# RWKV recurrence on TensorE: inversion in 32x32 diagonal blocks, and the keys, values and score blocks of a pair's heads in exchanged quadrants

## The diff under test

The inverse is built for the two 32x32 diagonal halves of each 64x64 matrix, kept compact (16 pair-chunks x 32 columns, the lower and the upper half on their own partitions), in levels 1 to 4, with products of 32x32 in four diagonal quadrants. A last step, `join_halves`, makes the corner block from both halves and the full matrix. The transposed keys, the values and the score blocks with keys change the place of a pair's two heads, so that their products use the two off-diagonal quadrants of the array, and in the scan `parts` issues a product that uses these in turn with one that uses the diagonal ones. In the scan the order of the products changes with it. Each part of the diff is cut to its core.

```diff
-                  ("lmask", 12 * CH), ("reset", T), ("win", 2 * 3 * P), ("before", P),
-                  ("cap", CAP), ("eye64", CH), ("e8", NE), ("tie", NE), ("places", 3 * NE), ("skip", NE), ("turn", NE),
+                  ("lmask", 10 * HB), ("reset", T), ("win", 2 * 3 * P), ("before", P),
+                  ("cap", CAP), ("eye32", HB), ("half", 2), ("e8", NE), ("tie", NE), ("places", 3 * NE), ("skip", NE), ("turn", NE),
                   ("resid", 2 * P)]:
...
     lm = []
+    j, i = (p % HB)[:, None], np.arange(HB)[None, :]
     for d in range(2):
-        for lev in range(6):
+        for lev in range(5):
             s = 1 << lev
             pair = j // (2 * s) == i // (2 * s)
             lo, hi = (j, i) if d == 0 else (i, j)
             lm.append(pair & (lo // s % 2 == 0) & (hi // s % 2 == 1))
     put("lmask", np.concatenate(lm, 1))
+    put("eye32", j == i)
+    put("half", np.stack([p % CH < HB, p % CH >= HB], 1))
...
-        rw_X, rw_XT = area(17184, 16, CH), area(18208, 16, CH)
-        rw_P = rw_cin.rearrange("p a b -> p (a b)").rearrange("p (m c) -> p m c", m=16)
-        rw_CT = rw_cex.rearrange("p a b -> p (a b)").rearrange("p (m c) -> p m c", m=16)
+        rw_X, rw_XB, rw_XT = area(17184, 16, HB), area(17696, 16, HB), area(18208, 16, CH)
+        rw_P, rw_CB, rw_CT = area(4352, 16, HB), area(4864, 16, HB), area(5376, 16, HB)
...
-                            last = mm(b[h:h + 64, ch * 64:(ch + 1) * 64], rw_sh[h:h + 64, 4 + q, ch * CH:(ch + 1) * CH],
+                            last = mm(b[64 - h:128 - h, ch * 64:(ch + 1) * 64],
+                                      rw_sh[h:h + 64, 4 + q, ch * CH:(ch + 1) * CH],
...
-                    for cp in range(2):
-                        b = open_bank(("rwM", L, dp, cp), "rw_M")
-                        for c in range(2):
-                            ch = 2 * cp + c
-                            for k, src in enumerate((rw_BT, rw_KT)):
-                                for h in (0, 64):
-                                    last = mm(b[h:h + 64, (2 * c + k) * P:(2 * c + k + 1) * P],
-                                              src[h:h + 64, dp, ch * CH:(ch + 1) * CH],
-                                              rw_AR[h:h + 64, dp, ch, :, :].rearrange("p a b -> p (a b)"),
-                                              start=True, stop=True)
-                        fill(last)
+                    b = [open_bank(("rwM", L, dp, k), "rw_M") for k in range(2)]
+                    for ch in range(NCH):
+                        for k, src in enumerate((rw_BT, rw_KT)):
+                            for h in (0, 64):
+                                to = 64 - h if k else h
+                                last = mm(b[k][to:to + 64, ch * P:(ch + 1) * P], src[h:h + 64, dp, ch * CH:(ch + 1) * CH],
+                                          rw_AR[h:h + 64, dp, ch, :, :].rearrange("p a b -> p (a b)"),
+                                          start=True, stop=True)
+                            if ch == NCH - 1:
+                                fill(last)
 
...
+                    if lev == 5:
+                        join_halves(L)
+                        continue
                     for d in range(2):
-                        n = 12 * L + 2 * lev + d
-                        pe.wait_ge(S["rw_CT"], n + 1)
+                        pe.wait_ge(S["rw_CT"], 10 * L + 2 * lev + d + 1)
                         pe.wait_ge(S["rw_X"], 10 * L + 2 * (lev - 1) + d + 1)
                         b = open_bank(("rwP", L, lev, d), "rw_P")
                         for m in range(8):
-                            for h in (0, 64):
-                                last = mm(b[h:h + 64, m * 64:(m + 1) * 64], rw_CT[h:h + 64, 8 * d + m, :],
-                                          rw_X[h:h + 64, 8 * d + m, :], start=True, stop=True)
+                            for r in range(0, P, HB):
+                                last = mm(b[r:r + HB, m * HB:(m + 1) * HB], rw_CT[r:r + HB, 8 * d + m, :],
+                                          rw_X[r:r + HB, 8 * d + m, :], start=True, stop=True)
                         fill(last)
                     for d in range(2):
-                        n = 12 * L + 2 * lev + d
-                        pe.wait_ge(S["rw_P"], n - 2 * L - 1)
-                        pe.wait_ge(S["rw_XT"], n - 1)
-                        b = open_bank(("rwQT", L, lev, d), "rw_XT", n + 1)
+                        pe.wait_ge(S["rw_P"], 9 * L + 2 * (lev - 1) + d + 1)
+                        pe.wait_ge(S["rw_XT"], 12 * L + 2 * (lev - 1) + d + 1)
+                        b = open_bank(("rwQT", L, lev, d), "rw_XT", 12 * L + 2 * lev + d + 1)
                         for m in range(8):
-                            for h in (0, 64):
-                                last = mm(b[h:h + 64, m * 64:(m + 1) * 64], rw_P[h:h + 64, 8 * d + m, :],
-                                          rw_XT[h:h + 64, 8 * d + m, :], start=True, stop=True)
+                            for r in range(0, P, HB):
+                                last = mm(b[r:r + HB, m * HB:(m + 1) * HB], rw_P[r:r + HB, 8 * d + m, :],
+                                          rw_XB[r:r + HB, 8 * d + m, :], start=True, stop=True)
                         fill(last)
                 pe.wait_ge(S["rw_tok"], 8 * (L + 1))
                 pe.wait_ge(S["rw_XT"], 12 * (L + 1))
 
                 lanes = lambda s: [(dp, (s if dp < 2 else NCH - 1 - s), h) for dp in range(4) for h in (0, 64)]
 
-                def part(b, s, lhs, rhs, start=False, stop=False):
-
-                    for dp, ch, h in lanes(s):
-                        last = mm(b[h:h + 64, dp * 64:(dp + 1) * 64], lhs(dp, ch, h), rhs(dp, ch, h),
-                                  start=start and dp == 0, stop=stop, skip_group_check=True)
+                def parts(*works):
+
+                    for at in range(0, 8, 2):
+                        for b, s, lhs, rhs, start, stop in works:
+                            for dp, ch, h in lanes(s)[at:at + 2]:
+                                last = mm(b[h:h + 64, dp * 64:(dp + 1) * 64], lhs(dp, ch, h), rhs(dp, ch, h),
+                                          start=start and dp == 0, stop=stop, skip_group_check=True)
                     return last
 
-                V = lambda dp, ch, h: rw_Vt[h:h + 64, dp % 2, ch, :]
+                V = lambda dp, ch, h: rw_Vt[64 - h:128 - h, dp % 2, ch, :]
                 AR = lambda k: lambda dp, ch, h: rw_AR[h:h + 64, dp, ch, k, :]
-                MM = lambda k: lambda dp, ch, h: rw_MM[h:h + 64, dp, ch, k, :]
+                MM = lambda k: lambda dp, ch, h: rw_MM[64 - h:128 - h, dp, ch, k, :] if k > 1 else \
+                    rw_MM[h:h + 64, dp, ch, k, :]
                 XT = lambda dp, ch, h: rw_XT[h:h + 64, dp * 4 + ch, :]
                 lane = lambda a: lambda dp, ch, h: a[h:h + 64, dp, :]
-                chunk = lambda a: lambda dp, ch, h: a[h:h + 64, dp, ch, :]
-
-                z = open_bank(("rwZ", L, 0), "rw_Z")
-                part(z, 0, MM(2), V, start=True)
+                Bt = lambda dp, ch, h: rw_Bt[h:h + 64, dp, ch, :]
+                Kt = lambda dp, ch, h: rw_Kt[64 - h:128 - h, dp, ch, :]
+
+                z, y = open_bank(("rwZ", L, 0), "rw_Z"), open_bank(("rwY", L, 0), "rw_Y")
+                inc(parts((z, 0, MM(2), V, True, False), (y, 0, V, MM(3), True, False)), "rw_from_V")
+                pe.wait_ge(S["rw_from_V"], L + 1)
                 for s in range(NCH):
-                    state = lane(rw_S2[:, s % 2, :, :])
+                    more = s < NCH - 1
+                    state, U = lane(rw_S2[:, s % 2, :, :]), lane(rw_U)
+                    if more:
+                        b = open_bank(("rwS", L, s), "dve_freed", bank=6 + s % 2)
                     pe.wait_ge(S["rw_S"], NCH * L + s + 1)
-                    fill(part(z, s, AR(0), state, stop=True), ("rwZ", L, s))
-                    y = open_bank(("rwY", L, s), "rw_Y")
-                    part(y, s, state, AR(1), start=True)
-                    part(y, s, V, MM(3))
+                    k_state = [(b, s, Kt, V, True, False)] if more else []
+                    fill(parts(*k_state, (z, s, AR(0), state, False, True)), ("rwZ", L, s))
                     u = open_bank(("rwU", L, s), "rw_U")
+                    z_next = []
+                    if more:
+                        z = open_bank(("rwZ", L, s + 1), "rw_Z")
+                        z_next = [(z, s + 1, MM(2), V, True, False)]
                     pe.wait_ge(S["rw_Z"], NCH * L + s + 1)
-                    fill(part(u, s, XT, lane(rw_Z), start=True, stop=True), ("rwU", L, s))
-                    if s < NCH - 1:
-                        b = open_bank(("rwS", L, s), "dve_freed")
-                        part(b, s, chunk(rw_Kt), V, start=True)
+                    fill(parts(*z_next, (u, s, XT, lane(rw_Z), True, True)), ("rwU", L, s))
+                    parts((y, s, state, AR(1), False, False))
```

(89 more changed lines are left out.)

## What the kernel has to compute

```python
for l in range(DEPTH):
    p = x @ w_in[l] + b_in[l]
    branches = (attention_mixer(...), rwkv7_mixer(...), s5_mixer(...), mlstm_mixer(...))
    for n in range(N_BRANCH):
        merged = merged + sigmoid(x @ w_gate[l, n] + b_gate[l, n]) * (branches[n] @ w_branch[l, n])
    x = layer_norm(ALPHA * x + merged @ w_out[l], ...)
    ff = swiglu(x, ...) if l % 2 == 0 else moe_swiglu(x, ...)
    x = layer_norm(ALPHA * x + ff, ...)
```

## The kernel as it stood

| | |
|---|---|
| Time, median of 3 runs (lowest, highest) | 1837.48 us (1836.63, 1839.95) |
| Profiled execution: time, its span | 1840.72 us, 1838.9 us |
| PE (matmul) busy | 1746.3 us, 95% of the span |
| PEld (weight load) busy | 1537.1 us, 84% |
| DVE (VectorE) busy | 729.6 us, 40% |
| ACT (ScalarE) busy | 367.4 us, 20% |
| Mean granted TensorE clock | 0.989 |
| Chain that ended last | PE 77%, DMA 15%, issue 3%, DVE 3%, ACT 2% |

### Its profile

One profiled execution on the slowest core, in us unless ns is written; L12 is line 12 of the kernel. 1 busy time (PEld: TensorE's weight loads), 2 busy tenths in 40 slices (PEclk: granted clock), 3 DMA queues, 4 the chain that ended last, 5 costly groups with the idle time before them and its releaser, 6 DMA issues.

```text
span 1838.9 us, 64800 instructions
## 1 busy us (share of the span) xinstructions
PE 1746.3 (95%) x29342; PEld 1537.1 (84%) x29342; DVE 729.6 (40%) x1818; ACT 367.4 (20%) x858; POOL 2.9 (0%) x12
## 2 busy tenths in 40 slices
PE   7999988999999999998899999999999999989997
PEld 6887876577777788797758999999999998989986
DVE  6976736211020397674525222222222221222224
ACT  5443412011000554331302000000000000000001
POOL 0000000000000000000000000000000000000000
PEclk9999999999999999999998999999999999999999
DMA  8323211624434333322174999999999999999994
GB/s 311 119 96 115 93 48 60 234 107 147 161 140 156 138 115 106 112 81 71 47 309 186 393 425 426 427 426 426 426 425 427 425 425 414 407 384 425 426 425 208
DMA packets 55111, 473.28 MB, mean 257 GB/s; under 512 B 5280, under 2 KB 5568, under 8 KB 20960
## 3 DMA queue, kind: packets, MB, share of 16 engines
q1 hardware_dynamic: 53456, 463.49, 62.9%
q10 hardware_dynamic: 1184, 5.75, 0.8%
q0 software_dynamic: 368, 2.64, 0.4%
HBM read 470.80 MB, written 1.06 MB: 257 GB/s over the span
## 4 chain that ended last, share of the span: by engine, by line
PE 77%; DMA 15%; issue 3%; DVE 3%; ACT 2%; SPq 0%; DVEq 0%; ACTq 0%
PE bank L1094 17%; DMA ring<-in_moe 15%; PE bank L866 11%; PE bank L1014 9%; PE bank L539 9%; PE bank L916 8%; PE bank L936 4%; PE bank L898 3%; PE bank L880 3%; PE bank L700 2%; PE bank L1041 2%; PE bank L1084 1%; PE bank L689 1%; PE bank L679 1%; PE bank L518 1%
## 5 line engine op out<-in xcount | busy, mean ns | idle before, releaser
L1094 PE MATMUL bank<-arena,ring 128*64 128x80 f32 (+2 forms) x8192 | 305.8, 232 | 21.1 <-DMA ring<-in_moe 12.4
L1094 PEld LDWEIGHTS bank<-arena,ring 128*64 128x64 f32 x8192 | 290.3, 137 | 28.2 <-issue 14.7
L2069 DVE TENSOR_TENSOR arena<-arena,bank 128x80 f32<-128x80 f32 (+2 forms) x224 | 52.9, 236 | 515.8 <-ACT arena L1384 515.8
L1384 ACT ACTIVATE arena<-bank 128x80 f32<-128x80 f32 (+3 forms) x246 | 61.2, 249 | 894.7 <-PE bank L1094 706.3
L866 PE MATMUL bank<-xT,ring 128*128 128x256 f32 x1024 | 227.8, 381 | 0.0
L1094 PE MATMUL bank<-arena 128*64 128x80 f32 (+2 forms) x6144 | 223.2, 232 | 0.5
L866 PEld LDWEIGHTS bank<-xT,ring 128*128 128x128 f32 x1024 | 193.0, 190 | 30.3 <-issue 4.7
L1094 PEld LDWEIGHTS bank<-arena 128*64 128x64 f32 x6144 | 214.8, 137 | 3.1 <-DMA arena<-in_moe 1.0
L1014 PE MATMUL bank<-arena,ring 128*64 128x80 f32 (+2 forms) x4096 | 163.4, 232 | 4.0 <-issue 4.0
L539 PE MATMUL bank<-xT,ring 128*128 128x256 f32 x704 | 157.5, 385 | 8.0 <-DMA ring<-in_w_in 8.0
L1014 PEld LDWEIGHTS bank<-arena,ring 128*64 128x64 f32 x4096 | 153.6, 137 | 8.6 <-issue 4.4
(11 more groups left out here) (414 smaller groups left out, 1547.7 us busy)
## 6 DMA issues: line engine op xcount, KB each, us to landing
ring<-in_moe SPq DMA_DIRECT2D x128, 1536.0 KB, 16.0
arena<-in_moe SPq DMA_DIRECT2D x96, 1536.0 KB, 15.2
ring<-in_ffn SPq DMA_DIRECT2D x22, 1536.0 KB, 6.4
ring<-in_w_gate SPq DMA_DIRECT2D x32, 1024.0 KB, 4.9
ring<-in_w_in SPq DMA_DIRECT2D x14, 1536.0 KB, 6.7
ring<-in_w_branch SPq DMA_DIRECT2D x8, 1024.0 KB, 4.9
ring<-in_w_out SPq DMA_DIRECT2D x8, 1024.0 KB, 6.6
arena<-ml_rows ACTq DMA_DIRECT2D x4, 512.0 KB, 4.3
```

What stands on the lines that cost most here:

```text
L1094: last = mm(bank[c:c + STRIP, g * CAP:g * CAP + n], w[:, at:at + STRIP], rhs[:, kt, 0:n], start=(kt == 0), stop=(kt == KT - 1), skip_group ...
L1384: f(ff_sl[:, i % 2, 0:n], bank[:, 0:n], ACT.Silu).then_inc(S["h_silu"], 1)
L2069: tt_(ACTIVE_H[:, i, 0:PLACES[e]], ff_sl[:, s % 2, 0:PLACES[e]], bank[:, CAP:CAP + PLACES[e]], ALU.mult)\
```

## Expected

It took TensorE, busy nearly all the time, to bound the time before the expert stage. Terms -5 -4 -4 -7 +4 = -16 us, 14 taken as likely since VectorE's evictions may hide part, gave 1823.5 us, range 1802 to 1844.

## On the chip

Slower: a run takes 0.52% more time than it did.

| | before | after |
|---|---|---|
| Median time | 1836.68 us (8 runs, 1833.68 to 1839.95) | 1846.08 us (8 runs, 1842.59 to 1849.56) |
| Ratio, with 95% interval | | 1.0052 (1.0039 to 1.0065) |
| Profiled execution: time, span | 1840.72, 1838.9 us | 1845.08, 1843.3 us |
| PE busy | 1746.3 us | 1727.8 us |
| Mean granted TensorE clock | 0.989 | 0.978 |

The change makes the kernel slower by 9.4 us, although TensorE is busy for 18.5 us less. The groups by line of PE in the profile after, whole kernel, show both. L683 and L692 are the two products of a level (before: L679 and L689), L753 and L760 those of `join_halves`, L705 the scan (before: L700), L653 the score blocks (before: L651), L895 and L909 the gates and quarters of other branches (before: L866 and L880).

The account below looks back on a forecast made before the run.

Parts of the forecast that it names:

- The sign: Whole kernel: faster by over 0.2% with chance 0.72, within 0.2% 0.10, slower by over 0.2% 0.18.
- The step that failed: Two RWKV passes before the expert stage: shortening TensorE's stream should move the end by about as much.
- the 2304 small instructions of both layers: Inversion's levels: 32-column instructions in four quadrants at about 17 ns, 39 us in place of 44.6, 5 us less.
- Score blocks: Score blocks, L651's 16.1 us: should lose a quarter from the exchanged heads, 4 us.
- Scan: Scan, L700's 32.0 us: two thirds interleaved between quadrants, at a third less, 7 us less.
- 4 us of new waits: Scan: nothing covers the wait for the copy of Z's last product; 0.53 us, eight times, 4 us more.
- the prediction's own third: Scan: the share of time the products interleaved between quadrants were to lose, within the 7 us less.
- The sixth level's 4 us: Inversion's sixth level: VectorE operations of 256 elements for 512, one mask step fewer; about 2 us per layer, 4 us less.
- The other side: Levels: 32-column instructions cost like 64-column ones, 76 us, 31 us more, ending near 1857 us; slower by over 0.2% 0.18.

## Afterwards

### Why the prediction was wrong

**The main cause.** The kernel got slower because TensorE ran out of instructions inside the inversion's levels. In the trace after, TensorE stands idle in the second product of the levels for 26.2 us, in seven stalls of 2.1 to 4.8 us in which it waits for nothing that the profile shows (the profile calls this "issue"). They recur 254 matmul instructions apart (once 380), not at a fixed place of the computation, and end 2.1 to 2.6 us after a 16 KB transfer on the instruction queue. In six of the seven that transfer moved only as a 1 MB load of weights ended. With these loads started after the level's products, and nothing else changed, the idle time fell to 11.9 us and the kernel from 1846.08 to 1831.7 us. With half a gate projection put between the two products as well, it fell to 2.8 us and the kernel took 1823.72 us.

**The sign.** The prediction said 1823.5 us, faster, with a range from 1802 to 1844; the kernel took 1846.08 us, slower than before by 9.4 us.

**The step that failed: TensorE's stream was taken as the sum of its products' durations, and the supply of instructions was put at nothing.** The prediction held that what shortens TensorE's products brings the end forward by about as much. It priced the 2304 small instructions of both layers at 17 ns by the number of columns, 39 us in place of 44.6, a gain of 5. They were quicker: 128 of them took 1.26 us, 9.8 ns each, and all took 28.9 us, a gain of 15.7. That pace is what costs. 128 such products and their weight loads, one block of instructions, last 1.3 us. In the kernel before, the 128 instructions of a level (L679 and L689) run from 201.16 us to the start of the next product at 205.06, 3.9 us, so the next block had more time to arrive:

```profile
201.16 2.08 PE L679 MATMUL bank<-arena 64*64 64x64 f32 x64
203.07 2.05 PE L689 MATMUL bank<-arena 64*64 64x64 f32 x64
205.06 1.09 PE L663 MATMUL bank<-cst,arena 128*128 128x128 f32 x8
```

A first sign was in the trace before: pauses of 0.42 and 1.00 us inside the scan's products, put down to "issue" as the stalls are. The prediction did not ask what they were.

**A second term that was missing: the clock.** After the stalls the granted clock fell to 0.5 of full speed, the 1.2 GHz level, and the gates that followed ran at it for a while. The kernel after, behind the first stall, around the end of the second, and behind the third:

```profile
204.20:207.40 3.20, 3.20 (x16) 2.87 (x16) 2.74 (x5) 2.22 (x9) 0.00 (x0) 0.50 0.02 5
217.90:224.50 6.60, 3.93 (x53) 3.25 (x54) 2.84 (x6) 0.43 (x1) 0.00 (x0) 0.50 0.06 22
234.70:241.50 6.80, 4.45 (x88) 3.75 (x89) 1.74 (x4) 0.00 (x0) 0.00 (x0) 0.51 0.02 5
```

The columns are the stretch, its length and PE busy, then PEld, DVE, ACT and POOL, granted clock, DMA share and GB/s. By stretch of the timeline around the levels of both layers and around the scan of the second, before:

```profile
185.00:250.00 65.00, 60.55 (x810) 54.43 (x807) 38.68 (x71) 23.55 (x59) 0.00 (x0) 0.95 0.24 82
790.00:850.00 60.00, 55.22 (x750) 49.16 (x748) 37.72 (x70) 22.72 (x58) 0.00 (x0) 1.00 0.26 89
850.00:890.00 40.00, 36.28 (x646) 30.87 (x640) 17.19 (x39) 11.26 (x21) 0.00 (x0) 1.00 0.16 55
```

and after:

```profile
185.00:250.00 65.00, 50.03 (x1078) 43.18 (x1079) 27.20 (x66) 20.24 (x56) 0.00 (x0) 0.87 0.23 74
790.00:850.00 60.00, 47.78 (x988) 41.54 (x981) 30.06 (x66) 19.03 (x53) 0.00 (x0) 0.85 0.20 72
850.00:890.00 40.00, 30.97 (x910) 26.66 (x910) 13.65 (x36) 5.15 (x14) 0.00 (x0) 0.87 0.17 56
```

The gates and branch quarters, which the change does not touch, took 235.3 + 63.3 us in place of 227.8 + 61.8: 9.0 us more. The scan paid as well: in its first step in the second layer, from 867 to 871 us, the clock was 0.50. This did not go away with the stalls: with half of each gate projection put between a level's two products the gates still took 234.4 us, behind waits for VectorE. That the clock falls because TensorE stands idle fits these rows, but no run tested it by itself.

**The other terms.** Score blocks: 4 us less predicted, 16.1 to 9.1 us measured, 7.0 less; the four quadrants did work. Scan: 7 us less against 4 us of new waits predicted, a net gain of 3; measured, busy time and waits went from 32.0 + 4.6 to 30.3 + 8.4 us, a loss of 2.1. Both were sized about right, the new waits (5.6 us for ScalarE's copies in place of 1.1) and the gain: with the exchanged heads and the scan's new order alone, where the scan's granted clock was 1.00, its products took 25.8 us, 6.2 less. (Two thirds of the scan were taken as interleaved; by the diff products of different quadrants alternate in 18 of 30, which makes 6.4 us by the prediction's own third.) In the whole change the lower clock took 30.3 - 25.8 = 4.5 us of that gain away. The sixth level's 4 us: TensorE's other waits in the inversion, the 26.2 us of stalls left out, were 9.3 us before and 8.4 after, so little of it came. The 3.51 us at which the prediction read the old sixth level was at a low clock as well (0.57 from 246 to 250 us); in the second layer the same instructions took 2.08 us.

**The sum, by the two traces.** -15.7 (inversion's products) - 0.9 (its waits) + 26.2 (instruction stalls) - 7.0 (score blocks) + 2.1 (scan, with 4.5 of the clock in it) + 9.0 (gates and quarters, at the lower clock) = +13.7 us. At the product that follows the scan in the second layer the kernel after is 895.93 - 882.09 = 13.8 us behind. That the two agree so closely is partly luck: the sum leaves out small groups, such as the transposes of tokens between the levels (6.0 us in place of 4.3, at the lower clock), and the groups overlap at their edges. The span ends 4.4 us later in these two profiles, and the timed medians differ by 9.4. The difference of 5.0 is that of the profiled executions from their medians: before, 4.0 us above, after, 1.0 below. From the 13.8 to the 9.4 the expert stage gave some of the loss back; in the two profiles TensorE stood idle for its weights and instructions 16.2 us in place of 21.1 at the loads' line. How much of that is the change was not separated.

**The other side as it was told.** The prediction's way to a slower end was a small product that costs what a large one does, 33 ns, and 1857 us. The direction was right and the reason the opposite: the products were too fast for what feeds them. With the inversion in 32x32 blocks alone the kernel took 1852.65 us; with the exchanged heads and the scan's new order alone 1824.97 us. So the two changes pull in opposite directions, and the sum has the sign of the first. Against 1835.97 us before, in the same series, they make +16.7 and -11.0, together +5.7 us; the whole change measured +9.4, and the rest is open.

### What to carry to other kernels

Many tiny matmul instructions in a row have a price that no row of a product shows: the stream of instructions itself. Count the instructions of a burst against its duration, and look for idle time put down to "issue" inside a run of equal instructions, at equal distances in instructions. Put large products between the small ones, and keep large loads from starting just ahead of a burst: here the release of a buffer a few microseconds later was worth 14 us. And ask whether the finer blocks are worth it at all: with the stalls down to 2.8 us the kernel took 1823.72 us, with the old inversion and the exchanged heads alone 1824.97.

### What the runs showed of the hardware

- A float32 32x32 product instruction in the four diagonal quadrants goes by at 9.8 ns (128 in 1.26 us), a 64x64 one in all four quadrants at 22 ns (32 in 0.69 us), in the two diagonal ones at 30 to 33 ns (64 in 1.91 us, 128 in 4.22 us). The Trainium skill, "TensorEngine Tiling (Array Packing)", section "Instruction Overhead", gives each matmul about 60 cycles; at 2.4 GHz that would be an estimated 25 ns. The 9.8 ns in four quadrants are far below it.
- Instructions come in transfers of 16 KB, and the engine stops when one is late: 4.37 us behind a weight load, 2.17 us with the DMA engines free, 0.15 us at the same place with large products in the block. In all seven stalls it resumed 2.1 to 2.6 us after a block had moved. The Trainium skill, "Runtime: NRT & Kernel Launch", section "Instruction fetch mechanics", says that programs are fetched in 16 KiB blocks of 256 instructions, the next while the current one runs, and that the cost of a boundary is mostly hidden. The trace agrees with the block (stalls 508 instructions apart, two blocks); it was not hidden here, 26.2 us.
- The instruction transfers share the DMA engines with the weights: with these 92.8% busy for 1.9 us, no block of instructions arrived. This was no strict order: in one of the seven stalls a block moved while the load kept the engines 96.6% busy (843.5 to 844.0 us).
